# Hybrid block with expert retrieval: chunk 0's later searches set among batch 1's front steps, the normed rows of a chunk computed from its x2 rows, and a rule for where ScalarE's Exp and Ln steps may stand

## The edit

Five things. (1) Chunk 0's searches for heads 2, 4 and 6 are taken out of batch 0's front and put at fixed groups of chunk 0 (from group 3, 5 and 7 on, one step after part 0 or part 2), among batch 1's front steps; only the search for heads 0 and 1 stays. Chunk 0's key lists move from `ocT`'s memory to `lists_own`, and `store_h` of batch 1 no longer waits for chunk 0's last search. (2) The normed rows are no longer written to device memory and loaded again: `load_chunk` loads the x2 rows alone, and a new VectorE step `norm_chunk` multiplies them by the kept inverse root (`root2`, one column for each chunk) and the gain; it stands near the end of the chunk before. (3) `load_chunk` of chunk 0 stands at its first query instead of behind the first search. (4) After a group's part 1, that is between its gelu and its diagonals, no front step with a name in `EXP_STEPS` (`norm_x`, `att_log`, `att_exp`, `root_mix`, `square_x2`, `gate_exp`, `final_root`) is placed; it waits for the end of part 2. (5) The waits on the stores count 16 for each chunk instead of 32.

```diff
@@ -41,6 +41,7 @@
 LISTS = 2 * PH
 SLOTS = PH * TOPK
 EARLY_PARTS = 1
+OWN_FIRST = 3
 PARTS = 3
 BODIES = SLOTS // 8
 RING = 8
@@ -188,9 +189,9 @@
         at(k + 3, "pe", "key_scores", bi, t)
         at(k + 4, "dve", "top_keys", bi, t)
         k += 1
-        if bi == 0 and (t + 1) % (2 * hs) == 0:
-
-            search(at, k + 4, chunks[0], t // 2 + 1 - hs)
+        if bi == 0 and t + 1 == 2 * hs:
+
+            search(at, k + 4, chunks[0], 0)
     if bi > 0:
         k += 4
         for c in [c for c in chunks if c not in LATE]:
@@ -201,6 +202,27 @@
 
 
 
+def own_search(h):
+
+    steps = {}
+
+    def at(k, eng, *phase):
+        steps.setdefault(k, []).append((eng, *phase))
+
+    search(at, 0, 0, h)
+    return [steps[i] for i in sorted(steps)]
+
+
+def own_places():
+
+    hs, places = heads_per_search(0), {}
+    for h in range(hs, PH, hs):
+        g = OWN_FIRST + h - hs
+        for i, step in enumerate(own_search(h)):
+            places.setdefault((g + (i + 1) // 2, 0 if i % 2 else 2), []).append(step)
+    return places
+
+
 COST = {"gate_h": 0.9, "conv_taps": 1.6, "att_soft": 0.8, "att_carry": 0.6, "gain_mix": 1.2, "add_mix": 1.3,
         "norm_x2": 1.2, "top_keys": 3.5, "pair_sums": 1.2, "top_pairs": 3.5, "gate_start": 0.8, "look_up": 3.8, "spread": 1.0,
         "experts": 0.8, "proj": 2.6, "att_z": 0.5, "att_suffix": 1.0, "att_out": 0.5, "out_proj": 3.5,
@@ -230,6 +252,8 @@
         return sum(COST.get(name, 0.0) for eng, name, *_ in step if eng == "dve")
 
     for step in front_steps(0):
+        if ("pe", "query", 0, 0) in step:
+            out.append(("front", "sp", "load_chunk", 0))
         out += phases(step)
         if known:
             for _ in range(EARLY_PARTS):
@@ -239,8 +263,10 @@
         for eng, name, *args in step:
             if name == "experts":
                 if not known:
-                    out.append(("front", "sp", "load_chunk", 0))
+                    out.append(("front", "dve", "norm_chunk", 0))
                 known = (args[1] + heads_per_search(0)) * TOPK // group_of(0)
+    own = own_places()
+    assert min(own) >= chunk0[early][:2]
     steps = {bi: front_steps(bi) for bi in range(1, len(BATCHES))}
     total = {bi: sum(weight(bi, s) for s in st) for bi, st in steps.items()}
 
@@ -257,6 +283,8 @@
             if c + 1 < CHUNKS:
                 out.append(("front", "sp", "load_chunk", c + 1))
             out.append(("body", c, 1, BODIES - 2))
+            if c + 1 < CHUNKS:
+                out.append(("front", "dve", "norm_chunk", c + 1))
             out.append(("body", c, BODIES - 1, 1))
         else:
             a, b = span[busy]
@@ -267,15 +295,21 @@
                     if done <= 0:
                         continue
                     out.append(("group", c, g, part))
+                    if c == 0:
+                        for step in own.pop((g, part), []):
+                            out += phases(step)
                     goal = total[busy] * (done + 0.01) / ((b - a) * SLOTS * PARTS - ahead)
                     while nxt[busy] < len(steps[busy]) and spent[busy] < goal:
-                        if part == 1 and dve_time(steps[busy][nxt[busy]]) > LONG_STEP:
+                        if part == 1 and (dve_time(steps[busy][nxt[busy]]) > LONG_STEP
+                                          or any(name in EXP_STEPS for _, name, *_ in steps[busy][nxt[busy]])):
                             break
                         spent[busy] += weight(busy, steps[busy][nxt[busy]])
                         out += phases(steps[busy][nxt[busy]])
                         nxt[busy] += 1
                 if g == (groups_of(c) // 4 if c + 1 < b and c + 1 not in LATE else groups_of(c) * 7 // 8):
                     out.append(("front", "sp", "load_chunk", c + 1))
+                if g == groups_of(c) * 31 // 32:
+                    out.append(("front", "dve", "norm_chunk", c + 1))
                 if g == 0 and c > 0:
                     out += [("front", "act", "final_root", c - 1)]
                 if g == groups_of(c) // 32 and c > 0:
@@ -450,6 +484,7 @@
         cb = cols[:, 7 * JW:8 * JW]
         tail = sb("tail", [P, JW, 2])
         st = sb("st", [P, 16])
+        root2 = sb("root2", [P, CHUNKS])
         dots = sb("dots", [P, RING])
         g_ge = sb("g_ge", [P, RING])
         g_w = sb("g_w", [P, RING])
@@ -469,7 +504,7 @@
         def tk(c, half, what, h=None):
             lc = BATCHES[batch_of(c)].index(c)
             o = (2 * half + what) * SLOTS
-            v = lists_own[:, o:o + SLOTS] if c in LATE else oflat[:, lc * 4 * SLOTS + o:lc * 4 * SLOTS + o + SLOTS]
+            v = lists_own[:, o:o + SLOTS] if c == 0 or c in LATE else oflat[:, lc * 4 * SLOTS + o:lc * 4 * SLOTS + o + SLOTS]
             if h is not None:
                 v = v[:, h * TOPK:(h + 1) * TOPK]
             return v
@@ -500,7 +535,6 @@
 
 
         x2_d = nc.dram_tensor("x2_scratch", (CHUNKS, P, D), F32).ap()
-        xn_d = nc.dram_tensor("xn_scratch", (CHUNKS, P, D), F32).ap()
 
 
         s_const = sem("s_const")
@@ -539,6 +573,7 @@
         s_spread = sem("s_spread")
         s_exp = sem("s_exp")
         s_chunk = [sem(f"s_chunk{i}") for i in range(2)]
+        s_xnc = sem("s_xnc")
         s_idx = sem("s_idx")
         s_go = sem("s_go")
         s_gat = [sem(f"s_gat{i}") for i in range(RING)]
@@ -650,7 +685,7 @@
                 elif name == "load_x_again":
                     c, = args
                     if c > BATCHES[batch_of(c)][0]:
-                        sp.wait_ge(s_spx, 32 * c)
+                        sp.wait_ge(s_spx, 16 * c)
                     else:
                         sp.wait_ge(s_hn, BATCHES[batch_of(c)][-1] + 1)
                     sp.dma_start(xb[:, 0, :], x[0, c * P:(c + 1) * P, :]).then_inc(s_x, 16)
@@ -658,11 +693,10 @@
                     c, = args
                     sp.wait_ge(s_xn2, c + 1)
                     sp.dma_start(x2_d[c], xb[:, 0, :]).then_inc(s_spx, 16)
-                    sp.dma_start(xn_d[c], xb[:, 1, :]).then_inc(s_spx, 16)
                 elif name == "load_keys":
                     bi, = args
                     c = BATCHES[bi][-1]
-                    sp.wait_ge(s_spx, 32 * (c + 1))
+                    sp.wait_ge(s_spx, 16 * (c + 1))
                     sp.wait_ge(s_full, use_no[("turn_xn", c, 1)] + 1)
                     sp.dma_start(xbflat, keys).then_inc(s_keysin, 16)
                 elif name == "load_chunk":
@@ -674,8 +708,7 @@
                         sp.wait_ge(s_exp, found(0, PH - 1))
                     if c in LATE:
                         sp.wait_ge(s_exp, found(c, PH - 1))
-                    sp.wait_ge(s_spx, 32 * (c + 1))
-                    sp.dma_start(xn[:, c % 2, :], xn_d[c]).then_inc(s_chunk[c % 2], 16)
+                    sp.wait_ge(s_spx, 16 * (c + 1))
                     sp.dma_start(acc[:, c % 2, :], x2_d[c]).then_inc(s_chunk[c % 2], 16)
                 elif name == "store_y":
                     c, = args
@@ -822,7 +855,7 @@
                     bi = batch_of(c)
                     if bi > 0:
                         act.wait_ge(s_full, use_no[("key_scores", bi - 1, LISTS - 1)] + 1)
-                    if bi > 0:
+                    if bi > 1:
                         act.wait_ge(s_exp, found([e for e in BATCHES[bi - 1] if e not in LATE][-1], PH - 1))
                     for k in range(KD):
                         u = ("turn_h", c, k // 4)
@@ -886,7 +919,7 @@
                     act.wait_ge(s_dve_free, freed_by[("proj", batch_of(c), len(proj_tiles()) - 1)][1])
                     if c > BATCHES[batch_of(c)][0]:
                         act.wait_ge(s_full, use_no[("turn_xn", c - 1, 1)] + 1)
-                        act.wait_ge(s_spx, 32 * c)
+                        act.wait_ge(s_spx, 16 * c)
                     nc.scalar.activation(xb[:, 1, 0:W], o_ps[:, :], ACT.Square)
                     nc.scalar.activation(xb[:, 1, W:2 * W].rearrange("p (j t) -> p j t", j=JW), ocT[:, :, span(c)],
                                          ACT.Square).then_inc(s_sq, 1)
@@ -904,7 +937,7 @@
                     act.wait_ge(s_full, use_no[("sum", c)] + 1)
                     ss(nc.scalar.activation(xb[:, 1, :], xb[:, 0, :], ACT.Square, accum_out=st[:, 8:9]))
                     ss(nc.scalar.activation(st[:, 9:10], st[:, 8:9], ACT.Ln, bias=eps[:, 0:1], scale=1.0 / D))
-                    nc.scalar.activation(st[:, 10:11], st[:, 9:10], ACT.Exp, scale=-0.5).then_inc(s_r2, 1)
+                    nc.scalar.activation(root2[:, c:c + 1], st[:, 9:10], ACT.Exp, scale=-0.5).then_inc(s_r2, 1)
                 elif name == "store_xn":
                     c, = args
                     for i in range(2):
@@ -1151,7 +1184,7 @@
                         add_rows(c, i, q, G, first, pe_slots(c, i, q))
                     return
                 if first and part == 0:
-                    dve.wait_ge(s_chunk[c % 2], 32 * (c // 2 + 1))
+                    dve.wait_ge(s_xnc, c + 1)
```

(11 more changed lines are left out.)

## The program it belongs to

```python
D_MODEL, SEQ, SB_HEADS, HEAD_DIM, CONV_K = 1024, 1024, 8, 64, 3
N_KEYS, PEER_HEADS, D_HALF, PEER_TOPK, PEER_CHUNK = 128, 8, 128, 16, 128

def stick_breaking_attention(q, k, v):
    # A[t,s] = beta_ts * prod_{s<j<t}(1-beta_tj), s < t strictly
    ...
        z = jnp.einsum('bhqd,bhkd->bhqk', qb, kb) * scale
        log_1m = jnp.where(mask, jax.nn.log_sigmoid(-z), 0.0)
        suffix = lax.cumsum(log_1m, axis=3, reverse=True) - log_1m
        a = jnp.where(mask, jnp.exp(jax.nn.log_sigmoid(z) + suffix), 0.0)
        outs.append(jnp.einsum('bhqk,bhkd->bhqd', a, vb))
    ...

def peer(xn, wq, keys, u_tab, v_tab):
    ...
    def chunk(xc):                                   # 128 tokens
        q = (xc @ wq).reshape(PEER_CHUNK, PEER_HEADS, PEER_DK)
        s1 = jnp.einsum('thd,hnd->thn', q[..., :D_HALF], keys[0])
        s2 = jnp.einsum('thd,hnd->thn', q[..., D_HALF:], keys[1])
        v1, i1 = lax.top_k(s1, PEER_TOPK)
        v2, i2 = lax.top_k(s2, PEER_TOPK)
        cand = (v1[..., :, None] + v2[..., None, :]).reshape(PEER_CHUNK, PEER_HEADS, -1)
        best, pos = lax.top_k(cand, PEER_TOPK)
        idx = jnp.take_along_axis(cand_idx, pos, axis=-1)
        g = jax.nn.softmax(best, axis=-1)
        act = jax.nn.gelu(jnp.einsum('td,thkd->thk', xc, u_tab[idx]))
        return jnp.einsum('thk,thkd->td', g * act, v_tab[idx])
    ...

def reference(x, ...):
    h = rmsnorm(x, mix_norm_g)
    q, k, v, gb, gc, hc = jnp.split(h @ w_in, 6, axis=-1)
    o_attn = stick_breaking_attention(heads(q), heads(k), heads(v))
    o_conv = short_gated_conv(gb, gc, hc, conv_w, conv_b)
    x = x + concatenate([rmsnorm(o_attn, ga), rmsnorm(o_conv, gc)]) @ w_out
    xn = rmsnorm(x, ffn_norm_g)
    x = x + peer(xn, peer_wq, peer_keys, peer_u, peer_v)
    return rmsnorm(x, final_norm_g)
```

## Baseline

| | before |
|---|---|
| time, median of 3 | 3197.33 us (3192.45 to 3197.36) |
| the profiled execution's own time | 3201.8 us, span 3200.1 us |
| PE busy | 2377.9 us (74%) |
| DVE busy | 2499.8 us (78%) |
| ACT busy | 996.5 us (31%) |
| POOL busy | 1526.3 us (48%) |
| DMA | 1209.11 MB, mean 378 GB/s |
| gathers (q0) | 1073.81 MB, 83.1% of 16 engines' span |
| mean granted TensorE clock | 0.863 |

### Profiler output for the unedited kernel

How to read it: one execution, slowest core, us unless ns; L and a number is a source line. 1 busy time by engine, 2 the same in 40 slices (tenths; PEclk the granted TensorE clock), 3 DMA queues, 4 the chain that set the end, 5 groups by cost and what they waited for, 6 DMA issues and landing times.

```text
span 3200.1 us, 28861 instructions
## 1 busy us (share of the span) xinstructions
PE 2377.9 (74%) x7332; PEld 1255.1 (39%) x7332; DVE 2499.8 (78%) x5544; ACT 996.5 (31%) x2273; POOL 1526.3 (48%) x1488
## 2 busy tenths in 40 slices
PE   8759868588888897777787888777677756555555
PEld 7538546245545454223563444344333311111111
DVE  1676759879888789887677888879977788888887
ACT  2131521332465411234116747412122221112111
POOL 0132333333443433455444545544455567776775
PEclk9879879889999898888988989878898987777777
DMA  6879789889988999999999999999999999999998
GB/s 244 312 296 385 292 344 397 337 331 402 374 333 323 373 419 338 351 382 380 419 419 396 380 356 406 388 420 412 381 397 407 418 422 422 422 422 422 422 422 346
DMA packets 184026, 1209.11 MB, mean 378 GB/s; under 512 B 20560, under 2 KB 20560, under 8 KB 52432
## 3 DMA queue, kind: packets, MB, share of 16 engines
q0 software_dynamic: 147456, 1073.81, 83.1%
q1 hardware_dynamic: 36432, 133.73, 10.9%
HBM read 1194.87 MB, written 12.58 MB: 377 GB/s over the span
## 4 chain that ended last, share of the span: by engine, by line
DVE 32%; DMA 26%; PE 23%; ACT 11%; issue 6%; POOL 2%; POOLq 0%; DVEq 0%; SPq 0%; ACTq 0%
DMA ring<-in_uv,cur_idx 24%; DVE ring L1158 13%; PE vacc L983 8%; DVE acc L1178 7%; PE bank L1021 5%; ACT L776 3%; PE bank L1089 3%; POOL ring L758 2%; ACT g_ge L797 2%; ACT diag L801 1%; PE bank L1017 1%; PE o_ps L987 1%; DVE lt L1295 1%; DMA xn_scratch<-xb 1%; DVE g_w L1167 1%
## 5 line engine op out<-in xcount | busy, mean ns | idle before, releaser
L983 PE MATMUL vacc<-ring,diag 128*128 128x512 f32 x1872 | 1180.7, 759 | 751.7 <-ACT diag L801 751.5
L758 POOL DMA_INDIRECT ring<-in_uv,cur_idx x1024 | 1197.2, 1169 | 1017.3 <-PE vacc L983 459.3
L1158 DVE CUSTOM_DVE_ANT_0 ring<-ring,xn 128x1024 f32<-128x1024 f32 x1024 | 1229.5, 1221 | 246.8 <-DMA ring<-in_uv,cur_idx 244.4
L983 PEld LDWEIGHTS vacc<-ring,diag 128*128 128x128 f32 x1872 | 395.6, 229 | 1404.9 <-ACT diag L801 1054.1
L1178 DVE SCALAR_TENSOR_TENSOR acc<-ring,g_w,acc 128x512 f32<-128x512 f32 (+1 forms) x854 | 689.1, 807 | 40.5 <-DVE g_w L1167 0.3
L749 POOL COPY cur_idx<-idx 128x2 uint32<-128x2 uint32 (+2 forms) x448 | 327.2, 730 | 631.5 <-DVE acc L1178 489.6
L797 ACT ACTIVATE g_ge<-dots 128x2 f32<-128x2 f32 (+1 forms) x448 | 91.2, 204 | 1656.2 <-DVE dots L1158 1655.5
L801 ACT ACTIVATE diag<-ident,g_w 128x128 f32<-128x128 f32 x936 | 322.1, 393 | 124.3 <-DVE g_w L1167 124.2
L1021 PE MATMUL bank<-hT,wpool 128*128 128x256 f32 (+2 forms) x1280 | 289.8, 385 | 3.3 <-ACT hT L831 3.3
L1021 PEld LDWEIGHTS bank<-hT,wpool 128*128 128x128 f32 x1280 | 223.6, 196 | 78.1 <-issue 19.5
L776 ACT ACT_TABLE_LOAD x187 | 239.9, 1283 | 4.1 <-PEq L1447 0.8
(11 more groups left out here) (143 smaller groups left out, 1602.6 us busy)
## 6 DMA issues: line engine op xcount, KB each, us to landing
wpool<-in_w_in SPq DMA_DIRECT2D x96, 512.0 KB, 7.9
wpool<-in_peer_wq SPq DMA_DIRECT2D x64, 512.0 KB, 8.7
wpool<-in_w_out SPq DMA_DIRECT2D x32, 512.0 KB, 7.9
ring<-in_uv,cur_idx POOLq DMA_INDIRECT x1024, 11.6
xb<-in_x SPq DMA_DIRECT2D x15, 512.0 KB, 8.3
x_scratch<-xb SPq DMA_DIRECT2D x8, 512.0 KB, 10.1
xn_scratch<-xb SPq DMA_DIRECT2D x8, 512.0 KB, 12.5
xn<-xn_scratch SPq DMA_DIRECT2D x8, 512.0 KB, 8.5
```

Of the source, the lines that this page charges most:

```text
L758: nc.gpsimd.indirect_dma_start(ring[:, s, :], None, uv, bass.IndirectOffsetOnAxis(ap=cur_idx[:, s:s + 1], axis=0))\
L983: ins = nc.tensor.matmul(vacc[:, :], diag[:, q * group_of(c) + s, :], ring[:, q * group_of(c) + s, D:D + PE_COLS], start=first and s == 0, ...
L1158: ins = nc.vector.tensor_tensor_reduce(out=ring[:, s, 0:D], in0=ring[:, s, 0:D], in1=xn[:, c % 2, :], scale=1.0, scalar=0.0, op0=ALU.mult, ...
```

## Forecast, written ahead of the run

Program order was taken to bound the kernel between the first gather and batch 1's projections, with TensorE full from 240 us and the DMA rate the limit later; 3197 - 18 - 12 - 5 = 3162 us, range 3138 to 3186 us.

## Measured

New time over old: 0.9959, so close to no change.

The kernel after took 3183.73 us (median of 5, 3178.41 to 3186.06) against 3195.72 us (median of 5) for the kernel before on the same chip: a ratio of 0.9959 with a 95% interval of 0.9943 to 0.9974. That is 12 us faster where 35 us were forecast (3162 us, range 3138 to 3186): the time lies inside the range, near its upper edge, with about a third of the gain.

The account below looks back on a forecast made before the run.

Parts of the forecast that it names:

- The searches: Chunk 0's last three searches leave the stretch where TensorE starves; batch 1 starts 25 to 30 us sooner, counted as 18 us.
- The remade rows: Not storing and loading normed rows drops 8.4 MB, 20 us of full DMA; VectorE gets 10 us; counted as 12 us.
- The rule: No table load with its steps between gelu and diagonals; diagonals and ring buffers come sooner, loads hardly change; counted as 5 us.
- strongest way to a slower kernel: Held-back Exp and Ln steps delay attention chains and next gelus, 0.12 us in 448 groups, 54 us; slower chance 0.07.

## Review

### Why the prediction was partly right and partly wrong

The main cause of the outcome is that two of the change's parts gained about 28 us together (24 by the ratio) and its third, the rule that no Exp or Ln step may stand between a gelu and its diagonals, cost between 7 and 16 us. With chunk 0's later searches moved and nothing else changed the kernel took 3176.2 us against 3196.0, 20 us faster. With the searches moved and the rows remade, without the rule, it took 3167.7 us, 28 us faster. All three: 3183.7 us against 3195.7, 12 us faster. With the rule cut down so that it spares the attention steps the kernel took 3169.5 us, at a ratio of 0.9909 to the kernel before (0.9924 with no rule at all), so the rule's cost is in essence those steps' new place.

**The searches: right.** The prediction said that moving chunk 0's three later searches out of the stretch in which TensorE starves, into one in which VectorE has room, lets batch 1 start 25 to 30 us sooner and is worth 18 us. Batch 1's first projection stood at 222.55 us in the chain before and at 195.73 us after, 27 us sooner; the searches alone brought 19.8 us, and chunk 0 took 23.9 us less. Chunk 1 was 3 us longer in that run, no more than executions scatter.

**The remade rows: right sign, too large.** The prediction counted 12 us: 8.4 MB less, 20 us of a full DMA, lowered as the DMA isn't full everywhere and VectorE gets 10 us of work. The two amounts came as said (8.39 MB; 8 passes of 1278 ns, 10.2 us). The worth was 8.5 us by the medians without the rule (3176.2 to 3167.7), 7 us by the ratios (0.9945 to 0.9924), and nothing with it (3180.3 us with the rows stored and loaded again, 3183.7 without, both at a ratio of 0.9959). Why it was less, and less still beside the rule, was not tried. Two things in the traces bear on it. Three of the 16 transfers stood in the attention of batch 2, where the DMA share is only 0.78 to 0.86. And the sum gave no term to what waits for a store. In the kernel before, the store of the normed rows is a piece of the chain of waits twice, 12.04 us at 402.78 and

```profile
1101.24 24.01 DMA xn_scratch<-xb
```

In the kernel after, the store of the x2 rows is a piece of 9.02 us at 380.25, and the second piece is gone: gathers stand in its place. So a piece of 24 us went from the chain and the kernel won 8.5 us at most.

**The rule: wrong sign, and the step that failed.** The prediction counted 5 us of gain, as diagonals and ring buffers would come sooner with no table load between gelu and diagonals. This is the step that failed: the diagonals came sooner, and the ring buffers did not. It named the opposite as its strongest way to a slower kernel (held-back steps delay the attention chains and the next gelus); that is what happened, at a size far under the 54 us it gave it. Put alone into the kernel before, the rule made it 6.6 us slower (ratio 1.0020, interval 1.0008 to 1.0032); taking it out of the kernel after gave 16 us by the medians and 11 by the ratios. Between the two profiled executions with and without it, 13.0 of 20.9 us lie in chunks 1 and 2: 437.3 and 412.8 us with the rule, 429.2 and 407.9 without. Nearly all of the attention of batch 2 stands in chunk 1. From the gelu of chunk 1's group 17 to that of group 31 the three kernels with the whole rule took 198.7 to 202.9 us and the three without it 187.8 to 192.1. The share of chunk 2 stays open: with the attention steps spared by the rule it took 411.9 us, between the two groups of kernels.

How it costs can be read from one group. In both kernels three attention steps stand in chunk 1's group 18. Before, one stands behind each part. After, none stands behind part 1 and two stand one after the other behind part 2. The kernel before, from just ahead of the gelu of group 18 to that of group 19 (start, duration in us, engine, line; in brackets the idle time before and its releaser):

```profile
876.56 0.69 DVE L1247 TENSOR_TENSOR rs<-rs,lb 128x512 f32<-128x512 f32 x1 [0.46 <-issue]
876.90 0.20 ACT L797 ACTIVATE g_ge<-dots 128x4 f32<-128x4 f32 x1
877.12 1.28 ACT L776 ACT_TABLE_LOAD   x1
877.39 0.69 DVE L1227 SCALAR_TENSOR_TENSOR lb<-bank,lt 128x512 f32<-128x512 f32 x1
...
878.00 0.15 DVE L1167 TENSOR_TENSOR g_w<-g_ge,gate 128x4 f32<-128x4 f32 x1
...
878.42 0.60 ACT L882 ACTIVATE ab<-bank 128x512 f32<-128x512 f32 x1
878.91 0.68 ACT L801 ACTIVATE diag<-ident,g_w 128x128 f32<-128x128 f32 x2
...
889.51 0.20 ACT L797 ACTIVATE g_ge<-dots 128x4 f32<-128x4 f32 x1
```

The kernel after, the same two gelus:

```profile
849.13 0.20 ACT L830 ACTIVATE g_ge<-dots 128x4 f32<-128x4 f32 x1
849.37 0.16 DVE L1200 TENSOR_TENSOR g_w<-g_ge,gate 128x4 f32<-128x4 f32 x1 [1.04 <-ACT g_ge L830]
849.57 0.69 ACT L834 ACTIVATE diag<-ident,g_w 128x128 f32<-128x128 f32 x2 [0.23 <-DVE g_w L1200]
...
850.28 1.28 ACT L809 ACT_TABLE_LOAD   x1
851.57 0.60 ACT L915 ACTIVATE ab<-bank 128x512 f32<-128x512 f32 x1
853.66 0.68 DVE L1280 TENSOR_TENSOR rs<-rs,lb 128x512 f32<-128x512 f32 x1
...
856.54 0.69 DVE L1280 TENSOR_TENSOR rs<-rs,lb 128x512 f32<-128x512 f32 x1 [1.36 <-PE bank L1083]
...
863.83 0.20 ACT L830 ACTIVATE g_ge<-dots 128x4 f32<-128x4 f32 x1
864.06 0.16 DVE L1200 TENSOR_TENSOR g_w<-g_ge,gate 128x4 f32<-128x4 f32 x1 [2.25 <-ACT g_ge L830]
```

The diagonals do come sooner: they start 0.44 us after the gelu (849.13 to 849.57) and not 2.01 us (876.90 to 878.91). But the pair of gelus lies 14.7 us apart instead of 12.6. Before, VectorE did the attention step's work (L1247 at 876.56 us, L1227 at 877.39) while ScalarE did the gelu, and went on to the weights with no wait. After, it stands idle for 1.04 and 2.25 us ahead of the weights, as nothing is placed there, and for another 1.36 us inside the second of two attention steps, as that one needs what the first has just started. VectorE has the same work in the stretch from group 17 to group 31 with and without the change (166.0 and 165.5 us), so its waits make the stretch longer. The waits for gelus grew by 6.8 us (5.7 to 12.5) and those for the attention's banks by 5.7, of 15.1 us in all (187.8 to 202.9 us); with the attention steps let back in the waits for gelus are 5.6 us and the stretch is 190.2 us. The buffers did not come sooner, as VectorE has to be done with them too. In this stretch GpSimd's waits for TensorE, ahead of new gathers, are 44.1 us in the kernel with the searches moved, the rows remade and no rule, and 33.5 us with the rule, so the sooner diagonals did help there. But its waits for VectorE are 48.8 and 78.0 us. Why the rule costs less in the kernel before (7 us) than in the kernel after (11 to 16) stays open.

Forbidding the slot behind part 0 instead took VectorE's waits for gelus in this stretch from 12.5 to 1.6 us and still gave 3189.1 us, at the same ratio of 0.9959 as the whole change: the attention steps are bunched there as well, and in its profile their own waits grew by more than the gelus' fell. So it seems that filling the time of the gelu and spacing the dependent steps both matter. How the rule's cost splits between the two was not measured by a run that changes one of them alone.

The Trainium skill, in "ScalarE: Activation LUTs", section "Table sets: the hidden batching unit", advises to batch activation calls by table set. In this case holding the steps back made no load fewer (189 with the rule and 189 without it, 187 in the kernel before): each gap between two gelus that holds an Exp step needs one pair of loads, wherever in the gap the step stands.

### What to carry to other kernels

Before steps are moved off a slot because they delay one engine, look at what they fill on the others: the step that stood between gelu and diagonals delayed ScalarE by 1.6 us and cost less time than it saved, as it covered a wait of VectorE. Two steps of one dependent chain in one slot waited for each other here, so it is worth trying them one to a slot. Moving work out of a stretch where everything waits in program order, into one where its engine has room, was worth most of what the next stage gained in its start: batch 1's projections began 27 us sooner, chunk 0 ended 24 us sooner by this part alone, and the kernel was 20 us faster.

### What the hardware showed

A switch of tables cost 1.28 us here and no more: in the kernel after a load starts at 850.28 us, as soon as the diagonals end (849.57 and 0.69 us), and the next activation starts at 851.57 us. In that kernel 132 of the 189 loads are followed by the next activation within 0.05 us. The Trainium skill's "ScalarE: Activation LUTs", section "What ACT_TABLE_LOAD costs", puts about 1283 ns for the load, which the trace confirms, and some 1380 ns of drain, 2.66 us in all for each switch, which this trace doesn't show; the measurement decides.
